# The third expert matrix as three fp32r products in a mixture-of-experts layer

**Profiler page.** How to read it: one execution, slowest core, us unless ns; L and a number is a source line. 1 busy time by engine, 2 the same in 40 slices (tenths; PEclk the granted TensorE clock), 3 DMA queues, 4 the chain that set the end, 5 groups by cost and what they waited for, 6 DMA issues and landing times.

```text
span 1666.7 us, 25487 instructions
## 1 busy us (share of the span) xinstructions
PE 1529.4 (92%) x7703; PEld 1167.4 (70%) x7704; DVE 1021.7 (61%) x1613; ACT 732.6 (44%) x1083; POOL 690.4 (41%) x741
## 2 busy tenths in 40 slices
PE   7799788889989999989988999999999999999991
PEld 2688687778889999974444666666666666666660
DVE  2866688656667557544764666666666556655554
ACT  2523344333443232211214666666666656655550
POOL 1645276322214333410362455544546445444440
PEclk9999899989999999999999999999999999999996
DMA  9320100000016556436156879999999999999975
GB/s 330 108 101 3 38 1 1 1 1 1 1 27 178 152 150 227 135 113 219 39 226 229 318 250 337 310 357 336 343 332 350 338 341 330 345 331 332 336 241 202
DMA packets 126850, 333.71 MB, mean 200 GB/s; under 512 B 21156, under 2 KB 76584, under 8 KB 102056
## 3 DMA queue, kind: packets, MB, share of 16 engines
q1 hardware_dynamic: 104552, 288.09, 46.9%
q0 software_dynamic: 21440, 42.04, 10.3%
q10 hardware_dynamic: 784, 2.65, 0.4%
HBM read 316.54 MB, written 47.95 MB: 219 GB/s over the span
## 4 chain that ended last, share of the span: by engine, by line
DMA 28%; PE 21%; DVE 2%; SPq 1%; issue 1%; ACT 1%; ACTq 0%; DVEq 0%; POOL 0%; POOLq 0%
DMA mem<-in_w_e 27%; PE psum L2315 5%; PE psum L1834 4%; PE psum L2296 2%; PE psum L2298 2%; PE psum L2297 2%; PE psum L1696 2%; SPq L2222 1%; PE psum L2304 1%; PE psum L2054 1%; DMA sums<-mem,si 1%; PE psum L1855 0%; DVE e_wlo L2410 0%; ACT e_whi L2010 0%; DMA mem<-sums 0%
## 5 line engine op out<-in xcount | busy, mean ns | idle before, releaser
L2410 DVE TENSOR_TENSOR e_wlo<-mem,e_whi 128x2048 fp32r<-128x2048 f32 x140 | 314.6, 2289 | 176.4 <-ACT e_whi L2010 176.3
L2010 ACT ACTIVATE e_whi<-mem 128x2048 fp32r (+1 forms) x140 | 260.7, 1909 | 107.1 <-SPq L2215 89.9
L2252 POOL TENSOR_TENSOR held<-nhalf 1x1 f32<-1x1 f32 x206 | 144.3, 701 | 294.1 <-ACT mem_h L2370 146.2
L2315 PE MATMUL psum<-mem 128*128 x560 | 253.5, 595 | 10.8 <-ACT mem L2378 10.5
L2296 PE MATMUL psum<-e_whi,e_xhi 128*128 128x512 f32 x560 | 228.1, 407 | 2.9 <-DVE e_xlo L2418 2.9
L2298 PE MATMUL psum<-e_wlo,e_xhi 128*128 128x512 f32 x560 | 222.1, 397 | 0.0
L2297 PE MATMUL psum<-e_whi,e_xlo 128*128 128x512 f32 x560 | 222.0, 396 | 0.0
L2315 PEld LDWEIGHTS psum<-mem 128*128 128x128 f32 x560 | 100.9, 190 | 114.9 <-issue 114.7
L1570 POOL TENSOR_TENSOR w_lo<-mem,w_hi 128x1024 fp32r<-128x1024 f32 x30 | 87.3, 2931 | 139.6 <-ACT w_hi L1507 139.6
L2296 PEld LDWEIGHTS psum<-e_whi,e_xhi 128*128 128x128 f32 x560 | 105.7, 189 | 25.7 <-issue 2.4
L2298 PEld LDWEIGHTS psum<-e_wlo,e_xhi 128*128 128x128 f32 x560 | 105.5, 188 | 25.6
(11 more groups left out here) (334 smaller groups left out, 3331.2 us busy)
## 6 DMA issues: line engine op xcount, KB each, us to landing
mem<-in_w_e SPq DMA_DIRECT2D x192, 1024.0 KB, 10.6
mem<-in_w_mod SPq DMA_DIRECT2D x24, 1024.0 KB, 10.9
mem<-in_w_in SPq DMA_DIRECT2D x16, 512.0 KB, 4.4
sums<-mem SPq DMA_DIRECT2D x10, 512.0 KB, 5.4
mem<-sums SPq DMA_DIRECT2D x10, 512.0 KB, 7.7
mem<-in_x_sample SPq DMA_DIRECT2D x8, 512.0 KB, 12.1
mem<-in_w_in SPq DMA_DIRECT2D x2, 2048.0 KB, 8.1
mem<-in_w_oa SPq DMA_DIRECT2D x8, 512.0 KB, 5.5
```

Of the source, the lines that this page charges most:

```text
L2010: act.activation(wHi13[b][:, a].rearrange("p k n -> p (k n)"), raw, ACT.Copy).then_inc(se["h13"], 1)
L2252: pool.tensor_tensor(held[:, c:c + 1], nhalf[0:1, 0:1], nhalf[0:1, 0:1], ALU.add)
L2315: mm = pe.matmul(pY[:, c * 512:(c + 1) * 512], gT[:, f, :], rows_.rearrange("p o w -> p (o w)"), start=(f == 0), stop=(f == 1))
L2410: dve.tensor_tensor(wLo13[b][:, a].rearrange("p k n -> p (k n)"), raw, wHi13[b][:, a].rearrange("p k n -> p (k n)").bitcast(F32), ALU.subt ...
```

**Starting point.**

| what | value |
|---|---|
| measured time, median of 3 | 1670.98 us |
| the profiled execution: its own time, and the span of its profile | 1668.47 us, 1666.7 us |
| busy share of the span | TensorE 92%, VectorE 61%, ScalarE 44%, GpSimd 41% |
| chain that ended last, whole span | DMA 28% (27% into the expert matrices), TensorE 21% |
| 1500 to 1600 us: DMA share, rate | 0.94, 338 GB/s |
| 1250 to 1600 us: ScalarE's rounding of the first pair waits for a landed matrix | 75.1 us in 20 waits |
| ScalarE, rounding 128x1024 (L1507), 128x2048 (L2010), mean of one | 1055 ns, 1909 ns |
| VectorE, remainder of 128x2048 (L2410), mean of one | 2289 ns, 2 per block |
| GpSimd, CAST of 128x1024 (L1119), mean of one | 1173 ns |
| GpSimd busy from 1100 to 1200 us | 50.91 us |

**Task.**

```python
def swiglu(x, w1, w3, w2):
    return (jax.nn.silu(x @ w1) * (x @ w3)) @ w2

def routed_experts(h, idx, w, w_e1, w_e3, w_e2):
...
    def run_block(args):
        xb, e = args
        return swiglu(xb, w_e1[e], w_e3[e], w_e2[e])

    yd = lax.map(run_block, (xd.reshape(n_blocks, EXPERT_BLOCK, d), blk_e)).reshape(n_rows, d)
    return jax.ops.segment_sum(yd * wd[:, None], td, num_segments=t)
```

**Modification.** The third matrix is split into a rounded half and a remainder too, and the gated rows with it, and the third product runs as three fp32r products per half and column group. The first half of the matrix (f = 0) is rounded by ScalarE and its remainder made by VectorE; for the second half GpSimd does both. The split matrix has one buffer. The remainder of the gated rows is a new subtraction of VectorE. The ring of landed third matrices goes from four slots to three, and a slot is free once its remainder has been made, where it was free after the product. The shared expert's matrix and the last gain rows (`g2b`) lie elsewhere, and the gain rows are loaded again near the end; a table of the order of slots is left out. ScalarE and VectorE take up their work in a new order. In the diff "..." marks what is left out.

```diff
     w13r = mem.at(M_R, RAW, 2 * KT * FE)
-    w2r = mem.at(M_R + 12288, RING, 2 * D)
+    w2r = mem.at(M_R + 12288, RAW, 2 * D)
     w13s = mem.at(M_R + 12288, 2, KT, FE)
-    SH = RING - 1
+    w2s = mem.at(M_SC + 2048, 2, D)
     gainb = mem.at(M_R + 20480, D)
 
     def w13_at(e):
         return mem.at(M_R + 4096 * (e % RAW), 2, KT, FE)
 
     def w2_at(e):
-        return mem.at(M_R + 12288 + 2048 * (e % RING), 2, D)
+        return mem.at(M_R + 12288 + 2048 * (e % RAW), 2, D)
 
     s_cst = sem("s_cst")
...
@@ -1956,7 +1956,8 @@
     s_rdy2 = sem("s_rdy2")
     s_tab = sem("s_tab")
     s_w13 = [sem(f"s_w13_{u}") for u in range(RAW)]
-    s_w2 = [sem(f"s_w2_{u}") for u in range(RING)]
+    s_w2 = [sem(f"s_w2_{u}") for u in range(RAW)]
+    s_g2 = sem("s_g2")
     w13_src = [I[n][0].rearrange("e (p k) n -> p e k n", k=KT) for n in ("w_e1", "w_e3")]
...
     wLo13 = [halves(f"e_wlo13_{b}", mem_at + 4 * o, 2, KT, FE) for b, o in enumerate((M_R + 20480, M_OA + 6144))]
+    w2Hi, w2Lo = (halves(n, mem_at + 4 * o, 2, D) for n, o in (("e_w2hi", M_SC + 2048), ("e_w2lo", M_OA)))
+    gHi, gLo = (halves(n, mem_at + 4 * o, 2, P) for n, o in (("e_ghi", B0 + 512), ("e_glo", M_SC + 8192)))
...
+
+    def raw_w2(slot, f):
+
+        return w2r[:, bass.ds(slot, 1), f * D:(f + 1) * D].rearrange("p o w -> p (o w)")
...
@@ -2036,7 +2043,6 @@
         load_w2(sp, 1)
         for t in range(2, NT):
             store_shared(t)
-        load_w2(sp, SH)
...
@@ -2225,8 +2229,10 @@
             sp.wait_ge(s_ove, 1)
             for e in range(RAW, NE + 3):
                 landed(e - 2, e - 3)
-                if RING <= e - 2 < NE:
-                    sp.wait_ge(se["y"], blocks_to(e - 2 - RING))
+                if RAW <= e - 2 < NE:
+                    read = blocks_to(e - 2 - RAW)
+                    sp.wait_ge(se["l2V"], read)
+                    sp.wait_ge(se["l2P"], read)
                     load_w2(sp, e - 2)
                 if e < NE:
                     sp.wait_ge(se["l13"], 2 * blocks_to(e - RAW))
...
@@ -2234,6 +2240,8 @@
 
             nb = sp.value_load(nblk[0:1, 0:1], min_val=NE, max_val=NBLK)
             sp.wait_ge(se["l13"], 2 * nb)
+            for a in range(2):
+                sp.dma_start(g2b[:, a, :], S["mod_rows"][a:a + 1, 3 * D:4 * D].to_broadcast([P, D])).then_inc(s_g2, 16)
...
+                def second_w2():
+                    m = n - 2
+                    expert = entry(pool, EXPERT1, m, 1, NE)
+                    slot = entry(pool, SLOT, m, 0, RAW - 1)
+                    pool.wait_ge(s_rdy2, expert)
+                    if first and m == 0:
+                        pool.wait_ge(sh["y"], NT)
+                    else:
+                        pool.wait_ge(se["y"], m)
+                    pool.tensor_copy(w2Hi[:, 1, :], raw_w2(slot, 1)).then_inc(se["p2"], 1)
+                    pool.wait_ge(se["p2"], m + 1)
+                    hold(pool, 2)
+                    pool.tensor_tensor(w2Lo[:, 1, :], raw_w2(slot, 1), w2Hi[:, 1, :].bitcast(F32), ALU.subtract)\
+                        .then_inc(se["l2P"], 1)
+
                 due(pool, guard(-1), gather)
+                due(pool, guard(2), second_w2)
                 due(pool, guard(3), scatter)
...
                 def down():
-                    slot = entry(pe, SLOT2, n - 2, 0, RING - 1)
                     pe.wait_ge(se["te"], n - 1)
+                    pe.wait_ge(se["tl"], n - 1)
                     if not (isinstance(n, int) and n == 2):
                         pe.wait_ge(se["ye"], n - 2)
-                    for c in range(2):
-                        for f in range(2):
-                            rows_ = w2r[:, bass.ds(slot, 1), f * D + c * 512:f * D + (c + 1) * 512]
-                            mm = pe.matmul(pY[:, c * 512:(c + 1) * 512], gT[:, f, :],
-                                           rows_.rearrange("p o w -> p (o w)"), start=(f == 0), stop=(f == 1))
+                    for f in range(2):
+                        pe.wait_ge(se["l2P" if f else "l2V"], n - 1)
+                        for c in range(2):
+                            cols_ = slice(c * 512, (c + 1) * 512)
+                            mm = thrice(pY[:, cols_], gHi[:, f, :], gLo[:, f, :], w2Hi[:, f, cols_], w2Lo[:, f, cols_],
+                                        f == 0, f == 1)
                     mm.then_inc(se["y"], 1)
...
-                def next_w13():
-                    expert = entry(act, EXPERT1, n + 1, 1, NE)
-                    slot = entry(act, SLOT13, n + 1, 0, RAW - 1)
-                    if not (isinstance(n, int) and n == 0):
-                        act.wait_ge(se["u"], n)
-                    else:
-                        act.wait_ge(s_acc, 16 * NT)
-                    act.wait_ge(s_rdy13, expert)
-                    for a in range(2):
-                        round_w13(act, slot, (u + 1) % 2, a)
+                def next_w13(a):
+                    slot = entry(act, SLOT, n + 1, 0, RAW - 1)
+                    if a == 0:
+                        expert = entry(act, EXPERT1, n + 1, 1, NE)
+                        if not (isinstance(n, int) and n == 0):
+                            act.wait_ge(se["u"], n)
+                        else:
+                            act.wait_ge(s_acc, 16 * NT)
+                        act.wait_ge(s_rdy13, expert)
+                    round_w13(act, slot, (u + 1) % 2, a)
+
+                def first_w2():
+                    slot = entry(act, SLOT, n - 1, 0, RAW - 1)
+                    act.activation(w2Hi[:, 0, :], raw_w2(slot, 0), ACT.Copy).then_inc(se["h2"], 1)
...
-                    act.activation(gT.rearrange("p f t -> p (f t)"), pG[:, 0:256], ACT.Copy).then_inc(se["te"], 1)
+                    act.activation(gHi[:, :, :].rearrange("p f t -> p (f t)"), pG[:, 0:256], ACT.Copy)\
+                       .then_inc(se["te"], 1)
...
                 due(act, guard(0), take_x)
-                due(act, guard(-1), next_w13)
+                due(act, guard(-1), lambda: next_w13(0))
+                due(act, guard(1), take_g)
+                due(act, guard(-1), lambda: next_w13(1))
+                due(act, guard(1), first_w2)
                 due(act, guard(2), take_y)
-                due(act, guard(1), take_g)
                 due(act, guard(0), silu)
...
-            def lo_w13(n, b, slot):
-
-                for a in range(2):
-                    dve.wait_ge(se["h13"], 2 * n + a + 1)
-                    raw = w13r[:, bass.ds(slot, 1), a * KT * FE:(a + 1) * KT * FE].rearrange("p o w -> p (o w)")
-                    dve.tensor_tensor(wLo13[b][:, a].rearrange("p k n -> p (k n)"), raw,
-                                      wHi13[b][:, a].rearrange("p k n -> p (k n)").bitcast(F32), ALU.subtract)\
-                       .then_inc(se["l13"], 1)
+            def lo_w13(n, b, slot, a):
+
+                dve.wait_ge(se["h13"], 2 * n + a + 1)
+                raw = w13r[:, bass.ds(slot, 1), a * KT * FE:(a + 1) * KT * FE].rearrange("p o w -> p (o w)")
+                dve.tensor_tensor(wLo13[b][:, a].rearrange("p k n -> p (k n)"), raw,
+                                  wHi13[b][:, a].rearrange("p k n -> p (k n)").bitcast(F32), ALU.subtract)\
+                   .then_inc(se["l13"], 1)
 
             def step(n, i, u, guard):
...
@@ -2420,8 +2451,20 @@
                                           xHi[:, 4 * h:4 * h + 4, :].bitcast(F32).rearrange("p k t -> p (k t)"),
                                           ALU.subtract).then_inc(se["xl"], 1)
 
-                def next_w13():
-                    lo_w13(n + 1, (u + 1) % 2, entry(dve, SLOT13, n + 1, 0, RAW - 1))
+                def next_w13(a):
+                    lo_w13(n + 1, (u + 1) % 2, entry(dve, SLOT, n + 1, 0, RAW - 1), a)
+
+                def low_g():
+                    dve.wait_ge(se["te"], n)
+                    dve.tensor_tensor(gLo[:, :, :].rearrange("p f t -> p (f t)"), pG[:, 0:256],
+                                      gHi[:, :, :].rearrange("p f t -> p (f t)").bitcast(F32), ALU.subtract)\
+                       .then_inc(se["tl"], 1)
+
+                def first_w2():
+                    slot = entry(dve, SLOT, n - 1, 0, RAW - 1)
+                    dve.wait_ge(se["h2"], n)
+                    dve.tensor_tensor(w2Lo[:, 0, :], raw_w2(slot, 0), w2Hi[:, 0, :].bitcast(F32), ALU.subtract)\
+                       .then_inc(se["l2V"], 1)
 
                 def product():
                     dve.wait_ge(se["sl"], n + 1)
@@ -2430,11 +2473,16 @@
                        .then_inc(se["g"], 1)
 
                 due(dve, guard(0), take_x)
-                due(dve, guard(-1), next_w13)
+                due(dve, guard(-1), lambda: next_w13(0))
+                due(dve, guard(1), low_g)
+                due(dve, guard(-1), lambda: next_w13(1))
+                due(dve, guard(1), first_w2)
                 due(dve, guard(0), product)
 
-            lo_w13(0, 0, 0)
+            for a in range(2):
+                lo_w13(0, 0, 0, a)
```

(34 more changed lines are left out.)

**Predicted.** The prediction took the arrival of the routed experts' matrices as the bound. GpSimd at 11.7 us against about 10.7 loses some 66 us over 66 steps; half, 33 us, less a few won on TensorE, gave 1700 us, range 1657 to 1755.

**Outcome.** New time over old: 1.0798, so slower.

The changed kernel takes 1802.17 us (median of 4 runs, 1795.48 to 1811.22) against 1670.91 us before: 131 us more, a ratio of 1.0798 (95% interval 1.0778 to 1.0819). That is outside the predicted range of 1657 to 1755 us, on the side that was forecast. The profile after is of the execution that took 1795.48 us.

A forecast was written before the change was run, and what follows sets the result against it.

The forecast's parts named there:

- the transfers bind and TensorE's saving is nearly worthless: Routed experts: arriving matrices bound the pace; TensorE's 0.8 us less per block, 56 us over 70 blocks, mostly cannot show.
- TensorE was said to end waits seldom: Routed experts before the change: TensorE, though busy, seldom ends a wait; no size was given.
- the 10 us that were left to be won: Weight transfers: the free 0.04 to 0.06 of their share leaves only about 10 us to be won.
- the new work of ScalarE and VectorE barely fits into their idle time: Per block: ScalarE's copy of 1.06 us, VectorE's subtraction of about 1.15 us and a small one barely fit idle time.
- GpSimd needs 11.7 us per block: GpSimd, per block: some 5.5 us of new work on top of 5.3 us busy and 0.9 us of issue gaps.
- a hold waits for VectorE's remainder: GpSimd beside VectorE: a hold of 0.18 us alone took 1.74 us, ending 0.04 us after VectorE's remainder.
- the discount: GpSimd's loss of some 66 us over 66 steps was halved to 33 us, as part of the waits lies in idle time.
- 10.7 us as the old pace: Block time before the change, taken as about 10.7 us and compared with GpSimd's 11.7 us.
- with one buffer the product waits: Third matrix's single remainder buffer: remainder starts only after the product before, and the next product waits for it; no size.

**Why the direction was right and the size was wrong.**

**The main cause.** The kernel is 131 us slower (1802.17 against 1670.91 us) because GpSimd and VectorE shut each other out. VectorE's weight remainders read two operands from SBUF; while one runs, GpSimd's copies, gather issues and holds (additions of one element before its gathers, scatters and remainders) wait for its end, and the other way round. Before the change GpSimd had 5.2 us of busy time per block and could afford that. With half of the third matrix's split on top, its instructions add up to 11.6 us per block, of which only 7.8 us are needed when VectorE leaves it alone. They overlap a little: 10.8 us of a block are busy, 1.4 us are mostly issue gaps, and a block takes 12.2 us instead of 10.3. The proof is one run: with all of GpSimd's new work in place, but one operand of VectorE's remainders taken from PSUM, the kernel took 1668.73 us, as long as before (1669.42 us in that series). With GpSimd's part left out it took 1669.30 us. So the loss needs both, the added work and the collisions; without either of them it is gone.

**That the transfers bind and TensorE's saving is nearly worthless: right in the outcome, with two slips.** The new third product takes 2.8 us instead of 3.6 (from 934.20 to 937.01 us in the trace after, where no wait falls into it). Where GpSimd is out of the way, this 0.8 us per block should show; both runs of that kind (1669.30 and 1668.73 us) came out at a ratio of 1.000 (0.999 to 1.0009), at a DMA share of 0.94 from 930 to 1600 us in the run with the PSUM operand (0.93 before). ScalarE waits 91.2 us for landed matrices there (85.6 us before). TensorE itself waits 40.1 us for VectorE's new remainder in that run (us in total, times, longest us):

```profile
PE psum L2320 <- DVE e_w2lo L2467: 40.1, 28, 2.1
```

The two slips are these. TensorE was said to end waits seldom, but in the kernel before ScalarE waited 131.7 us, in 50 waits, for TensorE's products between 930 and 1600 us, and TensorE's lines have 28% of the chain of that stretch beside the 66% of the transfers. And the 10 us that were left to be won do not follow from a free share of 0.04 to 0.06, which is 27 to 40 us of 670. With the PSUM operand the transfers have 66% of the chain again and TensorE 25%; that the saving went into waiting for the same transfers fits these rows, and no run isolates it.

**That the new work of ScalarE and VectorE barely fits into their idle time: right.** It is in both runs of 1669 us, the one with the PSUM operand and the one without GpSimd's part, and costs nothing that shows.

**That GpSimd needs 11.7 us per block (5.3 of old work, 5.5 of new, 0.9 of issue gaps): nearly the right total, from the wrong parts.** The new work, priced from like rows with a remainder of 2.93 us, measured 4.4 us (cast, hold and remainder), and 3.6 us where VectorE left it alone. The old work was left at 5.3 us, although the prediction had noticed that a hold waits for VectorE's remainder; it measured 7.2 us. The gather's issue grew from 1063 to 1834 ns, the scatter's from about 1606 to about 2040, and the index copy from 454 to 1151 (727 where VectorE's remainders read PSUM). Less what overlaps, the busy time came to the predicted 10.8 us: one error covered the other, which is luck. The gaps are 1.4 us instead of 0.9.

**The step that failed: the discount.** From 11.7 us the prediction subtracted 10.7 us as the old pace and then took half of the 66 us that the rest makes in 66 steps, 33 us, because part of GpSimd's waits would lie in its idle time. The old pace was 10.3 us (65 blocks in 670 us). And there was no idle time to absorb anything: the idle time before GpSimd's holds, 266.4 us before, nearly all of it waits for ScalarE, shrank to 13.7 us as GpSimd came to set the pace. Without the halving and with the right old pace, the prediction's own 11.7 us would have given 1.4 us in each of 70 blocks, 98 us, and a time of about 1769 us, not 1700. The rest up to 1802 us is the half microsecond per block by which 12.2 exceeds 11.7, the longer gaps.

**That with one buffer the product waits: true in the trace, not the cause.** TensorE waited 61.6 us for GpSimd's remainder between 930 and 1600 us (us in total, times, longest us):

```profile
PE psum L2320 <- POOL e_w2lo L2305: 61.6, 44, 3.2
```

But GpSimd's cast did not wait for the product in that stretch, and with the PSUM operand the buffer was the same and the 131 us were gone. When neither side waited for the other any more, the kernel took 1855.27 us. The wait was the sign of a late GpSimd, and removing it removed none of GpSimd's work or of its collisions.

**The smaller ring**, not priced in the prediction, costs 6 us in the kernel before (1675.35 us) and nothing that shows in the two runs of 1669 us, which have it too.

**What to carry to other kernels.**

Before half of a job goes to GpSimd, look at what VectorE runs beside it: remainders with both operands in SBUF and GpSimd's reads of SBUF went one after the other where they met. Adding the times of both, with the short copies and DMA issues that GpSimd already has, gives an upper estimate: here 5.8 us of VectorE's remainders and 7.8 us of GpSimd's work per block are 13.6 us, and 12.2 were measured. A tiny instruction that shows 1.74 us instead of 0.18 and ends with another engine's instruction is the sign of it, and here it stood in the trace before the change was made. And a new load on an engine is compared with the pace measured over the whole stretch, with no discount for idle time that vanishes once that engine is the slowest.

**What the runs showed of the hardware that was not expected.**

- The exclusion works in both directions, and the later instruction waits for the other to end: VectorE's remainder of 2048 columns took 4.35 us (2.29 alone) when it began 0.18 us after a GpSimd remainder of 2.38 us. The Trainium skill's page "SBUF — State Buffer", section "SBUF: two separate sides", says that whichever instruction starts first holds the shared pair to its end; the two orders seen here agree.
- The issue of an indirect gather is held up as well: 1834 ns on average beside remainders with two SBUF inputs, 1063 ns beside the same ones with a PSUM operand.
- A PSUM operand cost VectorE nothing: 2287 ns for 2048 columns with it, 2289 ns without.
- Taking the waits between TensorE and GpSimd away made the kernel slower, 1855.27 against 1802.17 us, with the same instructions on GpSimd and VectorE. VectorE's remainders of 2048 columns grew from 2447 to 2880 ns on average; why the collisions grew is open.
